# A hybrid decoder step on one core: context transposes, the first norm product and a weight split in another order at the opening

### What does this kernel compute?

```python
def rmsnorm(x, g):
    y = x * lax.rsqrt(jnp.mean(x * x, axis=-1, keepdims=True) + EPS)
    return y * g

def decoder_layer(x, c, lw, conv_ctx, ssm_h0, ffn_ctx, k_past, v_past):
    mod = jax.nn.silu(c) @ lw['w_ada'] + lw['b_ada']
    sh1, sc1, g1, sh2, sc2, g2 = jnp.split(mod[:, None, :], 6, axis=-1)
    h = rmsnorm(x, lw['g_pre_mix']) * (1 + sc1) + sh1
    m, k_new, v_new, ssm_new, conv_new = mixer(h, lw, conv_ctx, ssm_h0, k_past, v_past)   # begins with h @ w_in
    x = x + g1 * rmsnorm(m, lw['g_post_mix'])
    h = rmsnorm(x, lw['g_pre_ffn']) * (1 + sc2) + sh2
    f, ffn_new = conv_ffn(h, lw, ffn_ctx)                                                 # uses ffn_ctx as the conv's context
    return x + g2 * rmsnorm(f, lw['g_post_ffn']), (...)
```

### What was edited?

TensorE turns the contexts after six ada units instead of after eight, and no longer waits for the second modulation before it does so; the third bank for frow is now bank 2 instead of bank 6. VectorE multiplies the first quarter of x by the norm's reciprocal before the second group's row is copied out and runs `contexts` right behind it; in `quarter(0)` the gain alone releases ScalarE, and the first `lo` takes the place that `contexts` had. ScalarE modulates after one `hi` instead of after two.

```diff
@@ -844,21 +844,21 @@
                 ada()
             pe.wait_ge(rows_out, 6)
             mm(ps[:, 0, 0:T], ones[:], rT[:], start=True, stop=True).then_inc(sum_ready, 1)
-            for i in range(4):
+            for i in range(2):
                 ada()
-            fold()
             pe.wait_ge(rows_out, 7)
             pe.wait_ge(in_ctx, 64)
             pe.wait_ge(x_out, 4)
-            pe.wait_ge(root_ready, 1)
-            pe.wait_ge(mod_ready, 2)
             for n in range(3):
                 i = tr(ps[:, 3, n * 96:(n + 1) * 96], srow[0:96, n, :], 96)
             for n in range(4):
                 i = tr(ps[:, 4, n * P:n * P + 2 * FC], vrow[0:2 * FC, 2 + n, :], 2 * FC)
             for n in range(11):
-                i = tr(ps[:, (5, 6, 1)[n // 4], (n % 4) * P:(n % 4 + 1) * P], frow[:, n, :], P)
+                i = tr(ps[:, (5, 2, 1)[n // 4], (n % 4) * P:(n % 4 + 1) * P], frow[:, n, :], P)
             i.then_inc(rows_T, 1)
+            for i in range(2):
+                ada()
+            fold()
 
             for kind in MIXER:
                 if kind == "a":
@@ -1363,8 +1363,8 @@
             act.wait_ge(consts, 3)
             root(0, rT[:], 32 * DM)
             hi()
+            modulate(h_quarter, hhi, SH1, 0)
             hi()
-            modulate(h_quarter, hhi, SH1, 0)
 
             def from_psum(dst, n, i):
 
@@ -1673,7 +1673,7 @@
                        ps[:, 3, 0:288].rearrange("p (c b k g) -> p g c b k", c=3, b=NB, g=4)[:, g])
                 cp(vecT[:, 2:6, 0:2 * FC], ps[:, 4, :].rearrange("p (v k) -> p v k", v=4)[:, :, 0:2 * FC])
                 cp(rows[:, 0:4], ps[:, 5, :].rearrange("p (c r g) -> p c r g", c=4, g=8))
-                cp(rows[:, 4:8], ps[:, 6, :].rearrange("p (c r g) -> p c r g", c=4, g=8)).then_inc(rows_out, 1)
+                cp(rows[:, 4:8], ps[:, 2, :].rearrange("p (c r g) -> p c r g", c=4, g=8)).then_inc(rows_out, 1)
 
             def lo():
 
@@ -1722,12 +1722,17 @@
                 part = slice(4 * p, 4 * p + 4)
                 vec = vecT[:, 0, MODC + 4 * p:MODC + 4 * p + 4].unsqueeze(2).to_broadcast([P, QC, NSEQ])
                 dve.wait_ge(mod_ready, 2 * (p + 1))
-                c.link(stt(gainT[:, part], modT[:, SC1 + 4 * p:SC1 + 4 * p + 4, :], 1.0, vec, ADD, MUL))
-                if p:
+                if not p:
+                    c.settle()
+                i = stt(gainT[:, part], modT[:, SC1 + 4 * p:SC1 + 4 * p + 4, :], 1.0, vec, ADD, MUL)
+                if not p:
+                    i.then_inc(xr_ready, 1)
+                else:
+                    c.link(i)
                     dve.wait_ge(dt_full, p)
                     dve.wait_ge(h_hi, p)
                     dve.wait_ge(h_lo, p)
-                tt(hf[:], xT[:, part], rT[:].unsqueeze(1).to_broadcast([P, QC, T]), MUL).then_inc(xr_ready, 1)
+                    tt(hf[:], xT[:, part], rT[:].unsqueeze(1).to_broadcast([P, QC, T]), MUL).then_inc(xr_ready, 1)
                 dve.wait_ge(xr_ready, p + 1)
                 c.link(tt(smp(hf), smp(hf), per_seq(gainT[:, part], QC), MUL))
                 tt(smp(hf), smp(hf), per_seq(modT[:, SH1 + 4 * p:SH1 + 4 * p + 4, :], QC), ADD).then_inc(hs_ready, 1)
@@ -1799,10 +1804,11 @@
             dve.wait_ge(root_ready, norms[0])
             c.link(dve.reciprocal(rT[:], rT[:]))
             mod_of()
+            c.mark(tt(hf[:], xT[:, 0:QC], rT[:].unsqueeze(1).to_broadcast([P, QC, T]), MUL))
+            contexts()
             rows_of()
             mod_of()
-            quarter(0, contexts)
-            lo()
+            quarter(0, lo)
             lo()
 
             def ada(a):
```

### Where does the old version spend its time?

How to read it: one execution, slowest core, us unless ns; L and a number is a source line. 1 busy time by engine, 2 the same in 40 slices (tenths; PEclk the granted TensorE clock), 3 DMA queues, 4 the chain that set the end, 5 groups by cost and what they waited for, 6 DMA issues and landing times.

```text
span 1932.1 us, 32035 instructions
## 1 busy us (share of the span) xinstructions
PE 1756.3 (91%) x13877; PEld 1572.5 (81%) x13877; DVE 1015.7 (53%) x1343; ACT 661.2 (34%) x648; POOL 57.3 (3%) x153
## 2 busy tenths in 40 slices
PE   5888989998677977988995999999999999999997
PEld 3766878886555655557884999999999999999996
DVE  2334444554656323454446566656556566565566
ACT  3333131213733332123224343333333333333344
POOL 3000000000000000010000100000000000000000
PEclk8989999999788885598997999999999999999999
DMA  9677796987368973046781444545454544545441
GB/s 340 241 252 268 261 327 240 329 310 276 118 228 308 350 277 127 1 142 218 262 280 68 153 165 163 170 158 175 155 173 156 171 161 166 166 162 172 156 153 66
DMA packets 183077, 389.50 MB, mean 202 GB/s; under 512 B 7635, under 2 KB 16067, under 8 KB 182641
## 3 DMA queue, kind: packets, MB, share of 16 engines
q1 hardware_dynamic: 179488, 375.68, 56.5%
q0 software_dynamic: 2752, 9.24, 1.4%
q10 hardware_dynamic: 698, 2.55, 0.4%
HBM read 377.03 MB, written 10.41 MB: 201 GB/s over the span
## 4 chain that ended last, share of the span: by engine, by line
PE 81%; DVE 8%; ACT 4%; DMA 3%; issue 2%; SPq 1%; DVEq 0%; ACTq 0%
PE ps L783 14%; PE ps L782 14%; PE ps L784 14%; PE ps L763 6%; PE ps L764 6%; PE ps L765 6%; PE ps L704 4%; PE ps L743 4%; PE ps L960 2%; PE ps L993 1%; SPq L450 1%; PE ps L1106 1%; DVE wlo L1683 1%; PE ps L1097 1%; DMA raw<-in_w_in_dram 1%
## 5 line engine op out<-in xcount | busy, mean ns | idle before, releaser
L1683 DVE TENSOR_TENSOR wlo<-raw,whi 128x2048 fp32r<-128x2048 f32 x146 | 332.9, 2288 | 198.0 <-ACT whi L1355 196.4
L782 PE MATMUL ps<-h2hi,whi 128*128 128x288 f32 x1408 | 417.3, 296 | 12.3 <-DVE wlo L1683 12.3
L1355 ACT ACTIVATE whi<-raw 128x2048 fp32r<-128x2048 f32 x145 | 277.5, 1915 | 436.2 <-PE ps L784 373.3
L783 PE MATMUL ps<-h2lo,whi 128*128 128x288 f32 x1408 | 417.9, 297 | 0.0
L784 PE MATMUL ps<-h2hi,wlo 128*128 128x288 f32 x1408 | 417.6, 297 | 0.0
L782 PEld LDWEIGHTS ps<-h2hi,whi 128*128 128x128 f32 x1408 | 268.4, 191 | 12.9 <-issue 11.9
L783 PEld LDWEIGHTS ps<-h2lo,whi 128*128 128x128 f32 x1408 | 265.4, 188 | 0.0
L784 PEld LDWEIGHTS ps<-h2hi,wlo 128*128 128x128 f32 x1408 | 265.2, 188 | 0.0
L763 PE MATMUL ps<-hhi,whi_in 128*128 128x288 f32 x704 | 209.6, 298 | 7.7 <-DVE wlo L1683 7.1
L764 PE MATMUL ps<-hlo,whi_in 128*128 128x288 f32 x704 | 209.1, 297 | 0.0
L765 PE MATMUL ps<-hhi,wlo 128*128 128x288 f32 x704 | 208.9, 297 | 0.0
(11 more groups left out here) (426 smaller groups left out, 2440.0 us busy)
## 6 DMA issues: line engine op xcount, KB each, us to landing
raw<-in_w_ffn_in_dram SPq DMA_DIRECT2D x88, 1024.0 KB, 5.0
raw<-in_w_ada_dram SPq DMA_DIRECT2D x84, 1024.0 KB, 8.5
raw<-in_w_in_dram SPq DMA_DIRECT2D x44, 1024.0 KB, 5.3
raw<-in_w_ffn_out_dram SPq DMA_DIRECT2D x44, 1024.0 KB, 5.0
kring<-in_cache_k_dram SPq DMA_DIRECT2D x64, 512.0 KB, 5.8
vring<-in_cache_v_dram SPq DMA_DIRECT2D x64, 512.0 KB, 5.4
raw<-in_w_out_dram SPq DMA_DIRECT2D x14, 1024.0 KB, 7.5
araw<-in_w_ada_dram SPq DMA_DIRECT2D x8, 1024.0 KB, 18.8
```

Of the source, the lines that this page charges most:

```text
L782: mm(o, high[:, q, cols], xh, start=(first and q == 0), stop=False)
L783: mm(o, high[:, q, cols], xl, start=False, stop=False)
L1355: fn(high_of(g), landed_at(u), ACT.Copy).then_inc(hi_ready, 1)
L1683: tt(low_of(u), landed_at(u), high_of(g).bitcast(F32), SUB).then_inc(lo_ready, 1)
```

### How fast was the old version?

| what | value |
|---|---|
| time, median of 3 runs (lowest to highest) | 1929.06 us (1926.95 to 1942.0) |
| the profiled execution: its time, its span | 1934.29 us, 1932.1 us |
| PE busy; DVE busy; ACT busy, share of the span | 91%; 53%; 34% |
| chain that ended last, by engine | PE 81%, DVE 8%, ACT 4%, DMA 3% |
| one low-part subtraction, 128x2048 (L1683), mean | 2288 ns |
| PE busy in 20 to 40, 40 to 60, 60 to 80, 80 to 100 us | 14.24, 11.75, 20.00, 20.00 us of 20 |
| granted TensorE clock in the same stretches | 0.95, 0.62, 1.00, 1.00 |
| state_ffn_conv's rows (frow): issued at, to landing | 10.35 us, 9.0 us |
| ffn_conv_w's rows (vrow): issued at, to landing | 12.09 us, 9.6 us |

### Did it help?

About level: a run takes 0.44% less time than it did.

The changed kernel takes 1925.64 us (median of 20 runs, 1916.65 to 1932.38); the kernel before, run beside it 20 times, takes 1933.57 us (1926.95 to 1942.0). The ratio is 0.9956, 95% interval 0.9941 to 0.9970: faster by 0.44%, or about 8.5 us, with an interval of 5.8 to 11.4 us (0.0030 and 0.0059 of 1933.57).

A forecast was written before the change was run, and what follows sets the result against it. Bound: ada weights' arrival until 41 us, then the serial chain behind the second modulation, then TensorE. First product 5.2 us earlier, near 6 with faster transposes, taken as 5.5, less a little lost later: 1924 us, range 1918 to 1931.

The forecast's parts named there:

- the serial chain behind the second modulation: Opening: 18 transposes take 3.66 us, context copies run 48.09 to 51.59, then hlo and low parts; first product at 55.12.
- context rows that land late and hold TensorE up: Rival, last two ada units: transposes start only at 44.41, first product near 59, 1933 us; no separate chance given.
- the gain at the first product: End of the opening: first product starts at 49.9 instead of 55.12, 5.2 us earlier; near 6 with faster transposes; taken 5.5.
- The 18 transposes of the contexts: TensorE behind the sixth ada unit: 3.66 us, ending at 38.7, then 3.5 us of copies to 42.2.
- the row of the second group of modulation columns: VectorE's copy behind the context copies: at 41.41 before, forecast 0.8 us later, so modulation and gain end at 45.3.
- begin the modulation at once behind the gain: ScalarE in the opening: starts at once when the gain ends at 45.3, needs 2.06 and 1.16 us, to 48.5.
- a little of it to be lost in later waits: Behind the first product: a little of the 5.5 us gain is lost, giving 1924 us; the loss got no separate size.

### Why the time fell, and where the prediction was off

**The main cause.** The first product starts at 48.28 us instead of 55.12, 6.84 us earlier, and what follows moves along. The kernel became about 8.5 us faster (interval 5.8 to 11.4), in which 6.84 lies. The product needs hlo, the low part of the first quarter of h, and before it also waited for the low part of its first weights, which VectorE made behind hlo. Now hlo ends 4.5 us earlier (48.23 instead of 52.77), and the other 2.3 us are that low part, which VectorE makes while ScalarE modulates. Before, VectorE had to wait for transposes and make copies from 44.41 to 51.59 ahead of hlo, and ScalarE, with a second rounding of weights first (44.79 to 46.71), began to modulate at 46.61 instead of 43.58. Both orders had to change: with ScalarE's two roundings and VectorE's low parts put back in the old order only 1.7 us of the 6.84 were left, with the contexts put back 3.5. That a shift of the first product is handed on was shown by holding ScalarE back in the changed kernel: 19.04 us at the first product became 19.1 at the last of the four hlo, and 19.65 in the median, known to some 5 us.

**What the prediction had right.** It took the serial chain behind the second modulation as the bound, put transposes, copies and norm product into the idle time before 41 us, and forecast 5.2 to 6 us at the first product with everything behind moving along, 1924 us in all. The median is 1925.64. That this is so close is in part luck: the forecast took 5 us off the 1929.06 of three runs, while over twenty runs the kernel before has 1933.57 and the change takes 7.9 off in the medians. A start that was too low and a gain that was too small offset each other. The rival that it named, context rows that land late and hold TensorE up, did not come: the transposes started at 34.65, right behind the sixth ada unit (33.65 + 1.07).

**The step that was too small: the gain at the first product, forecast as 5.2 us, near 6 if the transposes ran faster, taken as 5.5, and measured as 6.84.** The terms, in order:
- The 18 transposes of the contexts were taken at 3.66 us, as they had run, and the copies behind them to 42.2, so that VectorE's next copy, the row of the second group of modulation columns, came 0.8 us late. The transposes took 1.98 us (34.65 to 36.63), the copies ended at 40.2, and the row was copied at 40.20, 1.2 us *earlier* than before. The granted clock between 33 and 42 us was 1.00 instead of 0.79, because TensorE had work between the ada units (the products that make the modulation): the last ada unit took 1.07 us instead of 1.94, and the fold that turns the row 1.06 instead of 1.88. With the contexts put back behind them they took 1.77 and 1.87; with idle transposes between the units of the kernel before, 1.07 and 1.06. The Trainium skill ("TensorE: Matmul & The Clock Gate", What's actually happening) says that a gate in front of the array passes half of the pulses or all, by how busy the array has lately been; these durations agree.
- ScalarE was forecast to begin the modulation at once behind the gain, the factor that it needs from VectorE, at 45.3. The gain ended at 42.47, and modulation began at 43.58, held by ScalarE's first rounding of weights, which was just running out (41.76 + 1.91): the prediction had not put that rounding into the sum. So of the 2.8 us by which the gain was early against the forecast, the rounding took back 1.1; the 1.7 left are about the 1.64 by which 6.84 exceeds 5.2. The Trainium skill ("PSUM — Partial Sum Buffer", Engine vs sequencer instructions) calls the queues of ScalarE and VectorE strict FIFO; the trace agrees, with an input ready at 42.47 and its instruction starting at 43.58.
- About 0.3 us of the lead is there before ScalarE begins: its first rounding, released by the landing of the weights, starts at 41.76 instead of 42.08 (41.61 to 42.08 over the seven traces of this case). Whether the new order has a part in this is not shown.
- The clock alone, with the order of before, gave 1.6 us at the first product (55.12 to 53.51, measured with idle transposes on TensorE between and behind the last ada units). By itself it does not explain the gain; how much of the 6.84 it carries beside the new order was not measured apart.
- The product of x with the norm's reciprocal counts for 0.5 of its 1.36 us: put back behind the gain it moved the first product from 48.28 to 48.75, in one trace each.

**The step that did not show: "a little of it to be lost in later waits".** In the two traces the lead falls from 6.84 us at the first product to 4.8 at the last hlo (287.1 to 282.3), which looks like a loss. But from the first product to the last hlo the seven traces take between 232.0 and 234.8 us, and not longer where the product starts earlier: 234.0 in the changed kernel, 232.0 with the norm product put back, 234.8 with the contexts put back, 232.0 in the kernel before, and 234.1 with ScalarE held back by 19 us. So the 2 us are most likely scatter between executions. One source is seen: the first product begins at the lower clock (granted 0.50), TensorE having idled before it, and how long it stays there differs. Two matmuls of the changed kernel, and the copy of the first finished pair, then, in the second block, that copy in the kernel before:

```profile
53.01 0.44 PE L764 MATMUL ps<-hlo,whi_in 128*128 128x288 f32 x1
...
53.46 0.29 PE L763 MATMUL ps<-hhi,whi_in 128*128 128x288 f32 x1
...
54.06 0.65 ACT L1377 ACTIVATE proj<-ps 128x576 f32<-128x576 f32 x1 [5.42 <-PE ps L765]
```

```profile
60.18 0.65 ACT L1377 ACTIVATE proj<-ps 128x576 f32<-128x576 f32 x1 [10.31 <-PE ps L765]
```

A matmul takes 0.44 us at the lower level (granted clock 0.50 from 48.3 to 53.2) and 0.29 at the higher (1.00 from 53.5 to 60). The changed kernel ran 5.2 us at the lower level (48.28 to 53.46), the kernel before 3.5 (55.12 to 58.62), so that the lead at the first pair is 6.1 us. Over the seven traces, of kernels that differ only in the opening, this time lay between 3.3 and 5.9 us; the two shortest, 3.3 and 3.5, belong to the two shortest stretches to the last hlo.

**What a single trace cannot say.** The spans of the two profiled executions differ by 3.8 us, the medians by 7.9. Two of the altered kernels, the one with idle transposes and the one with the old order of roundings and low parts, had first products 5 us later than the changed kernel's and yet shorter spans, 1921.3 and 1922.9 against 1928.3 us. In the one where idle transposes had been added to the kernel before, the stretch from ScalarE's first copy of the finished keys (456.4) to its rounding of the attention's result (720.7) took 264.3 us, against 272.9 in the kernel before (457.1 to 730.0), though nothing there had been altered. Over the seven traces this stretch took 264.3 to 272.9 us. The three traces at 264.3 to 266.1 had a mean granted clock of 0.85 or 0.86 in it, the four at 269.3 to 272.9 one of 0.83 or 0.84, so the scatter goes with TensorE's clock; whether the clock is its cause was not tested. An effect of 7 us is read from the place where it arises and from medians of many runs, not from one pair of spans.

### What carries over to other kernels?

When a serial chain stands between two busy stretches, list for each engine in it what its queue holds ahead of the needed instruction. Here VectorE had the copies of the contexts there and, behind hlo, a low part, and ScalarE a rounding that was not needed yet; changing only the contexts or only the order of roundings and low parts gained 1.7 or 3.5 us of 6.84. Look for idle time upstream in which that work is ready to run; work that is moved there may run faster than its row says, and may speed up its neighbours, if the row was taken at a low granted clock. Behind the change ask what the chain ends on next: here the first rounding on ScalarE (to 43.67), while the gain was ready at 42.47; letting modulation go first was not tried.

### What was not expected of the hardware?

Work put into TensorE's gaps made the work around it faster: 18 transposes took 1.98 us between the ada units against 3.66 us behind them, and the last ada unit 1.07 against 1.94 us, at a granted clock of 1.00 against 0.79 between 33 and 42 us. And a product that starts after an idle stretch ran at the lower clock for a time that differed from trace to trace, 3.3 to 5.9 us. By an estimate from the traces, where matmuls start every 0.24 us at the lower level and every 0.13 at the higher, this difference moves the end of the first pair by up to 1.2 us.
